# Layer 1's matmuls of 64 rows on two column groups, and all its queries ahead of the rounds

**Profiler page.** The page is one execution under the profiler, slowest core; times in us unless marked ns, Lnnn a source line. Parts: engine busy times, 40 slices in busy tenths (PEclk is TensorE's granted clock), DMA queues, the critical chain, the costliest instruction groups (busy, mean ns, idle before and its releaser), DMA issues.

```text
span 886.8 us, 7577 instructions; the slowest of 8 cores (856.7 to 886.8 us)
## 1 busy us (share of the span) xinstructions
PE 667.3 (75%) x2268; PEld 355.3 (40%) x2268; DVE 496.7 (56%) x1178; ACT 286.1 (32%) x815; POOL 288.4 (33%) x265
## 2 busy tenths in 40 slices
PE   0168999777888777676666666766989769999895
PEld 0157888664435232332222222223877433333131
DVE  0753456444556474756667573434266358586974
ACT  1131123132434343343434242224122135243443
POOL 3020042122433324343334333402025135555670
PEclk9979998677778999999999999996999789999999
DMA  9999997799999999999999999999899969978983
GB/s 259 346 340 286 333 321 244 253 340 334 348 352 355 346 348 344 364 337 353 346 343 346 350 351 347 365 343 327 291 328 383 353 220 341 345 275 298 307 302 126
DMA packets 43273, 285.77 MB, mean 322 GB/s; under 512 B 7584, under 2 KB 7712, under 8 KB 9184
## 3 DMA queue, kind: packets, MB, share of 16 engines
q0 software_dynamic: 29104, 185.36, 60.2%
q1 hardware_dynamic: 13408, 96.74, 32.1%
q10 hardware_dynamic: 720, 3.19, 1.3%
HBM read 305.97 MB, written 1.31 MB: 347 GB/s over the span
## 4 chain that ended last, share of the span: by engine, by line
DMA 44%; PE 32%; DVE 14%; ACT 5%; issue 3%; POOL 0%; SPq 0%; ACTq 0%; POOLq 0%; DVEq 0%; PEldq 0%
DMA gring<-in_uv_dram,idx 21%; DMA gring_mix<-in_uv_dram,idx 17%; PE ps L670 12%; PE ps L499 8%; DVE wring L880 4%; PE ps L621 3%; DVE gring L1083 3%; DMA vec<-in_vecs_dram 3%; DMA wring<-in_in_t_dram 2%; DMA wring<-in_ada_t_dram 2%; PE ps L528 2%; DVE gring_mix L1083 2%; ACT diag L844 1%; PE ps L574 1%; PE ps L593 1%
## 5 line engine op out<-in xcount | busy, mean ns | idle before, releaser
L670 PE MATMUL ps<-gring,diag 128*128 128x512 f32 (+1 forms) x480 | 244.0, 641 | 86.9 <-ACT diag L844 85.6
L1083 DVE CUSTOM_DVE_ANT_0 gring<-gring,h 128x1024 f32<-128x1024 f32 x120 | 146.2, 1224 | 130.3 <-DMA gring<-in_uv_dram,idx 130.0
L442 POOL DMA_INDIRECT gring<-in_uv_dram,idx x120 | 141.0, 1175 | 226.1 <-PE ps L670 160.9
L670 PEld LDWEIGHTS ps<-gring,diag 128*128 128x128 f32 (+1 forms) x480 | 78.8, 180 | 244.5 <-ACT diag L844 153.4
L670 PE MATMUL ps<-gring_mix,diag 128*128 128x512 f32 (+1 forms) x288 | 142.5, 626 | 42.5 <-ACT diag L844 41.9
L880 DVE CUSTOM_DVE_ANT_0 wring<-wring,c_b 128x1024 f32<-128x1024 f32 x96 | 114.5, 1222 | 47.4 <-DMA wring<-in_ada_t_dram 47.1
L838 ACT ACTIVATE act_h<-hid 128x1 f32<-128x1 f32 x192 | 38.7, 202 | 289.9 <-DVE hid L1083 289.7
L1083 DVE CUSTOM_DVE_ANT_0 gring_mix<-gring_mix,h 128x1024 f32<-128x1024 f32 x72 | 88.2, 1225 | 76.3 <-DMA gring_mix<-in_uv_dram,idx 75.7
L442 POOL DMA_INDIRECT gring_mix<-in_uv_dram,idx x72 | 87.1, 1209 | 112.3 <-PE ps L670 102.2
L670 PEld LDWEIGHTS ps<-gring_mix,diag 128*128 128x128 f32 (+1 forms) x288 | 46.3, 176 | 127.8 <-ACT diag L844 79.9
L499 PE MATMUL ps<-hT,wring 128*128 128x128 f32 (+4 forms) x512 | 77.5, 309 | 4.9 <-DMA wring<-in_in_t_dram 1.6
(11 more groups left out here) (140 smaller groups left out, 554.4 us busy)
## 6 DMA issues: line engine op xcount, KB each, us to landing
wring<-in_ada_t_dram SPq DMA_DIRECT2D x48, 1024.0 KB, 12.4
wring<-in_in_t_dram SPq DMA_DIRECT2D x20, 1024.0 KB, 16.1
wring<-in_q_t_dram SPq DMA_DIRECT2D x16, 1024.0 KB, 12.0
wring<-in_out_t_dram SPq DMA_DIRECT2D x8, 1024.0 KB, 12.9
sk<-in_sk_t_dram POOLq DMA_DIRECT2D x2, 1024.0 KB, 21.1
gring<-in_uv_dram,idx POOLq DMA_INDIRECT x120
gring_mix<-in_uv_dram,idx POOLq DMA_INDIRECT x72
xs<-in_x_n_dram ACTq DMA_DIRECT2D x1, 1024.0 KB, 16.0
```

Source lines behind the costliest of these rows:

```text
L442: pool.indirect_dma_start(slot(R)[0:NROW[l]], None, uv, bass.IndirectOffsetOnAxis(ap=idx[0:NROW[l], r:r + 1], axis=0), bounds_check=DEPTH ...
L670: last = mm(ps[0:n_own, half], diag[0:n_row, R % DIAGS, 0:n_own], slot(R)[0:n_row, D + half * 512:D + (half + 1) * 512], start=r == 0, sto ...
L1083: V.tensor_tensor_reduce(slot(R)[0:n_row, 0:D], slot(R)[0:n_row, 0:D], h2[0:n_row], 1.0, 0.0, ALU.mult, ALU.add, hid[0:n_row, r:r + 1]).th ...
```

**Timings so far.**

| | before |
|---|---|
| time, median of 3 runs | 882.34 us (880.54 to 888.0) |
| the profiled execution: its time; span of its slowest core, 2 | 888.57 us; 886.8 us |
| spans of cores 0 to 7 in it | 873.4, 856.7, 886.8, 863.7, 877.8, 862.6, 864.9, 860.8 us |
| PE, DVE, ACT, POOL busy in that span | 75%, 56%, 32%, 33% |
| DMA moved, mean rate | 285.77 MB, 322 GB/s |
| chain that ended last, by engine | DMA 44%, PE 32%, DVE 14%, ACT 5% |
| first gather issued in layer 1, core 2 | 721.43 us |
| moved by core 2's DMA from 720 us on (windows' GB/s times length, summed) | 47.1 MB |
| last gather issued, landed, core 2 | about 864 us, 874.6 us |

**Task.**

```python
D_MODEL, PEER_HEADS, PEER_KEYS, PEER_TOPK, PEER_HALF = 1024, 8, 128, 16, 128

def _peer(x, w_q, sub_keys, u, v):
    q = (xt @ w_q).reshape(T, PEER_HEADS, 2, PEER_HALF)
    s = jnp.einsum('thpd,hpkd->thpk', q, sub_keys).astype(jnp.float32)
    sv, si = lax.top_k(s, PEER_TOPK)
    cand = (sv[:, :, 0, :, None] + sv[:, :, 1, None, :]).reshape(T, PEER_HEADS, PEER_TOPK * PEER_TOPK)
    top, f = lax.top_k(cand, PEER_TOPK)
    i1 = jnp.take_along_axis(si[:, :, 0], f // PEER_TOPK, axis=-1)
    i2 = jnp.take_along_axis(si[:, :, 1], f % PEER_TOPK, axis=-1)
    experts = i1 * PEER_KEYS + i2
    gates = jax.nn.softmax(top, axis=-1)
    # for each token: 8 heads x 16 experts
    h = jax.nn.gelu(jnp.einsum('tkd,td->tk', u[experts], x))
    return jnp.einsum('tk,tkd->td', gates * h, v[experts])

# in a layer:  x = x + gt2 * _peer(h, wq_l, sk_l, u_l, v_l)
```

**Modification.** In layer 1 two heads' query matmuls write rows 0 to 63 and 64 to 127 of one PSUM bank, in turn; one transpose serves both, and each head's scores go to its own 64 rows without a zero-padded sum. In the rounds, the two halves of the sum (512 columns each) go to rows 0 to 63 of one bank and 64 to 127 of the other. All 4 groups are queried ahead of the rounds. In both layers, routing steps of groups from the second on are spread one to a round, where they stood two to a round in the first eight.

```diff
--- before.py
+++ after.py
@@ -64,7 +64,7 @@
 GROUPS = tuple(PH // c for c in COPIES)
 ROUNDS = tuple(TOPK * g for g in GROUPS)
 ROUTE_STEPS = 16
-QUERIED = (4, 2)
+QUERIED = (4, 4)
 
 
 SH1, SC1, GT1, SH2, SC2, GT2 = (KC * i for i in range(6))
 ...
@@ -310,6 +310,11 @@
 
         return 8 + 2 * NBK[l] + 8
 
+    def sums(l, half):
+
+        first = NCT[1] * half if l else 0
+        return ps[first:first + NCT[l], half]
+
     def pj_freed(eng, l, i):
 
         b = i - (8 + 2 * NBK[l])
@@ -367,7 +372,7 @@
             pool.dma_start(pool_blk[:], pool_t[l]).then_inc(mix_ld.sem, 16)
             pool.dma_start(bias[0:NCT[l], :, 0:NKEY[l]], bias_n[l, 0:NCT[l], :, 0:NKEY[l]]).then_inc(bias_ld.sem, 16)
             if l:
-                pool.wait_ge(sc_mm.sem, sc_mm.at(0, PH))
+                pool.wait_ge(sc_mm.sem, sc_mm.at(0, GROUPS[0]))
             pool.dma_start(sk[:].rearrange("p h k -> p (h k)"), sk_t[l]).then_inc(sk_ld.sem, 16)
 
 
@@ -612,47 +617,45 @@
             pe.wait_ge(pool_evac.sem, pool_evac.at(l, 2))
             pe.wait_ge(sk_ld.sem, sk_ld.at(l, 16))
 
-            def queries(h):
-
-                w = weight("q", h)
-                if h >= 2:
-                    pe.wait_ge(pt_evac.sem, pt_evac.at(l, h - 1))
+
+            copies = range(COPIES[l])
+            rows_of = lambda c: slice(c * n_own, (c + 1) * n_own)
+
+            def queries(g):
+
+                w = [weight("q", COPIES[l] * g + c) for c in copies]
+                if g >= 2:
+                    pe.wait_ge(pt_evac.sem, pt_evac.at(l, g - 1))
                 for k in range(KC):
-                    last = mm(ps[0:n_own, 4 + h % 2, 0:2 * P], h2T[:, k, 0:n_own], w[:, k], start=k == 0, stop=k == KC - 1)
+                    for c in copies:
+                        last = mm(ps[rows_of(c), 4 + g % 2, 0:2 * P], h2T[:, k, 0:n_own], w[c][:, k],
+                                  start=k == 0, stop=k == KC - 1)
                 last.then_inc(pq_mm.sem, 1)
-                pe.wait_ge(pq_mm.sem, pq_mm.at(l, h + 1))
-                pe.sem_inc(w_used.sem, 1)
-
-            def turned(h):
-
-                pe.wait_ge(pq_evac.sem, pq_evac.at(l, h + 1))
-                place = ident[0:n_own, 0:n_row]
-                if COPIES[l] > 1:
-                    skip = (COPIES[l] - 1 - h % COPIES[l]) * n_own
-                    place = const("shift")[0:n_own, skip:skip + n_row]
+                pe.wait_ge(pq_mm.sem, pq_mm.at(l, g + 1))
+                pe.sem_inc(w_used.sem, COPIES[l])
+
+            def turned(g):
+
+                pe.wait_ge(pq_evac.sem, pq_evac.at(l, g + 1))
                 for q in range(2):
-                    last = mm(ps[:, 4 + h % 2, (2 + q) * P:(2 + q) * P + n_row], pq[0:n_own, h % 2, q * P:(q + 1) * P], place,
-                              start=True, stop=True)
+                    last = turn(ps[:, 4 + g % 2, (2 + q) * P:(2 + q) * P + n_row], pq[0:n_row, g % 2, q * P:(q + 1) * P],
+                                ident[0:n_row, 0:n_row])
                 last.then_inc(pt_mm.sem, 1)
 
             def scores(g):
 
-                pe.wait_ge(pt_evac.sem, pt_evac.at(l, COPIES[l] * (g + 1)))
+                pe.wait_ge(pt_evac.sem, pt_evac.at(l, g + 1))
                 if g >= 2:
                     pe.wait_ge(sc_evac.sem, sc_evac.at(l, g - 1))
                 for q in range(2):
-                    for c in range(COPIES[l]):
-                        h = COPIES[l] * g + c
-                        last = mm(ps[0:n_row, 2 + g % 2, q * NK:(q + 1) * NK], pqT[:, h % 2, q, 0:n_row], sk[:, 2 * h + q],
-                                  start=c == 0, stop=c == COPIES[l] - 1)
+                    for c in copies:
+                        last = mm(ps[rows_of(c), 2 + g % 2, q * NK:(q + 1) * NK], pqT[:, g % 2, q, rows_of(c)],
+                                  sk[:, 2 * (COPIES[l] * g + c) + q], start=True, stop=True)
                 last.then_inc(sc_mm.sem, 1)
 
             for g in range(QUERIED[l]):
-                heads = range(COPIES[l] * g, COPIES[l] * (g + 1))
-                for h in heads:
-                    queries(h)
-                for h in heads:
-                    turned(h)
+                queries(g)
+                turned(g)
                 scores(g)
                 if g == 0:
 
@@ -667,17 +670,16 @@
                 R = rnd(l, r)
                 pe.wait_ge(diag_rdy.sem, R + 1)
                 for half in range(2):
-                    last = mm(ps[0:n_own, half], diag[0:n_row, R % DIAGS, 0:n_own],
+                    last = mm(sums(l, half), diag[0:n_row, R % DIAGS, 0:n_own],
                               slot(R)[0:n_row, D + half * 512:D + (half + 1) * 512],
                               start=r == 0, stop=r == ROUNDS[l] - 1)
                 last.then_inc(v_mm.sem, 1)
                 g, s = divmod(r, TOPK)
                 if g + QUERIED[l] < GROUPS[l]:
-                    first = COPIES[l] * (g + QUERIED[l])
-                    if s in QUERY_AT[l]:
-                        queries(first + QUERY_AT[l].index(s))
-                    if s in TURN_AT[l]:
-                        turned(first + TURN_AT[l].index(s))
+                    if s == QUERY_AT:
+                        queries(g + QUERIED[l])
+                    if s == TURN_AT:
+                        turned(g + QUERIED[l])
                     if s == SCORE_AT:
                         scores(g + QUERIED[l])
                 if r == GATE_ROW_AT[l]:
 ...
@@ -1082,9 +1080,8 @@
                 dve.wait_ge(g_ld[R % GR].sem, 16 * (R // GR + 1))
                 V.tensor_tensor_reduce(slot(R)[0:n_row, 0:D], slot(R)[0:n_row, 0:D], h2[0:n_row], 1.0, 0.0,
                                        ALU.mult, ALU.add, hid[0:n_row, r:r + 1]).then_inc(u_dot.sem, 1)
-                if g + 1 < GROUPS[l]:
-                    for step in STEPS_AT.get(s, ()):
-                        routing_step(l, g + 1, step)
+                for group, step in STEPS_AT[l].get(r, ()):
+                    routing_step(l, group, step)
                 if r in ADA_AT[l]:
                     modulate(*later[ADA_AT[l].index(r)])
                     if r == ADA_AT[l][-1] and l + 1 < DEPTH:
@@ -1097,7 +1094,9 @@
             dve.wait_ge(gt_evac.sem, gt_evac.at(l, 2))
             for half in range(2):
                 cols = slice(half * 512, (half + 1) * 512)
-                V.tensor_tensor(xs[0:n_own, 1, cols], ps[0:n_own, half], gt2_row[0:n_own, cols], ALU.mult).then_inc(out_g.sem, 1)
+                first = NCT[1] * half if l else 0
+                V.tensor_tensor(xs[0:n_own, 1, cols], sums(l, half), gt2_row[first:first + n_own, cols], ALU.mult) \
+                    .then_inc(out_g.sem, 1)
             for half in range(2):
                 cols = slice(half * 512, (half + 1) * 512)
                 dve.wait_ge(out_g.sem, out_g.at(l, half + 1))
@@ -1120,9 +1119,16 @@
 
 
 
-STEPS_AT = {s: (2 * s, 2 * s + 1) for s in range(ROUTE_STEPS // 2)}
+
+
+STEPS_AT = tuple({} for _ in range(DEPTH))
+for _l in range(DEPTH):
+    for _g in range(1, GROUPS[_l]):
+        for _s in range(ROUTE_STEPS):
+            _r = _s // 2 if _g == 1 else TOPK * (_g - 1) - 8 + _s
+            STEPS_AT[_l].setdefault(_r, []).append((_g, _s))
 EXP_AT = 5
-QUERY_AT, TURN_AT, SCORE_AT = ((4,), (3, 9)), ((7,), (6, 12)), 14
+QUERY_AT, TURN_AT, SCORE_AT = 4, 7, 14
 ADA_AT = (tuple(range(20, 20 + 7 * 12, 7)), tuple(range(40, 48)))
 GATE_ROW_AT = (20, 50)
 H2_BANKS = (2, 3, 6, 7)
 ...
```

More of the change, by code:

```diff
@@ L76 @@
 NCONST = 0
-for _name, _n in (("ident", P), ("pair", NCT[1]), ("shift", 3 * NCT[1]), ("sel0", NBK[0] * NSEG[0]),
+for _name, _n in (("ident", P), ("pair", NCT[1]), ("sel0", NBK[0] * NSEG[0]),
                   ("sel1", NSEG[1]), ("own1", NCT[1]), ("rows0", NCT[0]), ("back0", NCT[0]), ("rows1", NCT[1]), ("mask0", NSEG[0]), ("mask1", NSEG[1]), ("rcnt0", 2 * NCT[0]), ("rcnt1", 2 * NCT[1]),
@@ L787, in _, with query_out, turned_out @@
                   scale=gs[:, l, 1, k:k + 1], bias=mods[:, l, SH2 + k:SH2 + k + 1]).then_inc(h2a_evac.sem, 1)
[L789 to L802, removed]
+            def query_out(g):
+                act.wait_ge(pq_mm.sem, pq_mm.at(l, g + 1))
+                if g >= 2:
+                    act.wait_ge(pt_mm.sem, pt_mm.at(l, g - 1))
+                nc.scalar.copy(pq[0:n_row, g % 2], ps[0:n_row, 4 + g % 2, 0:2 * P]).then_inc(pq_evac.sem, 1)
+            def turned_out(g):
+                act.wait_ge(pt_mm.sem, pt_mm.at(l, g + 1))
+                if g >= 2:
+                    act.wait_ge(sc_mm.sem, sc_mm.at(l, g - 1))
+                nc.scalar.copy(pqT[:, g % 2, :, 0:n_row],
+                               ps[:, 4 + g % 2, 2 * P:4 * P].rearrange("p (q n) -> p q n", q=2)[:, :, 0:n_row]) \
                     .then_inc(pt_evac.sem, 1)
@@ L815, in _ @@
             for g in range(QUERIED[l]):
[L816 to L823, removed]
+                query_out(g)
+                if g == 1 + l:
+                    gate_exp(0)
+                    table(ACT.Gelu_apprx_tanh)
```

(6 more changed lines are left out.)

**Effect.** Change in run time: -1.6%.

| | before | after |
|---|---|---|
| time, median of 10 runs each | 888.58 us (878.93 to 917.5) | 873.95 us (864.67 to 894.28) |
| ratio, 95% interval | 1 | 0.9837 (0.9767 to 0.9908) |
| profiled execution: time; span of the slowest core | 888.57; 886.8 us (core 2) | 869.71; 867.9 us (core 0) |

A forecast was written before the change was run, and what follows sets the result against it. The prediction took core 2 to be bound by transfers once TensorE's time halved: 10 us saved there plus 3.5 us of earlier start make 13.5 us, from 882 to 869 us, range 861 to 879.

The forecast's parts named there:

- Two column groups would run side by side: Layer 1's TensorE matmuls: overlap removes half of PE's time; without it the time stays near 882 us, perhaps 878.
- The first gather 3.5 us sooner, from the first pair's queries: Ahead of layer 1's first gather: a head's queries take 3.6 us, so the first pair saves 3 to 4 us.
- Transfers bind core 2 then, 10 us less than before: Core 2 from 720 us on: 47.1 MB at 340 GB/s is 138 us, allowed 145, against 155 before.
- A round's sum, four matmul records of 1.93 us, would take about 1 us: Layer 1's rounds on TensorE: a round's four matmuls fall from 1.93 us to about 1 on two column groups.
- The four heads moved ahead of the rounds would cost 7 us where TensorE idles 7 us anyway: Layer 1: four heads' queries, 14.5 us, leave the rounds and cost 7 us ahead of them, in PE's idle time.
- The slower case that the prediction named: Column-group matmuls each run longer, eight heads delay the first sum over 15 us, kernel 893 us; slower by over 1%: 0.07.
- The latent cores' floor: Core 6, with DMA share 1.00 at 341 GB/s, has little to win; its end at 864.9 us is the floor.
- The prediction's sum: Whole kernel: 10 us from core 2's transfers plus 3.5 us of earlier start, 13.5 us, from 882 to about 869.

**Why the prediction was right, and which step was not.**

**The cause.** Before, TensorE had about 40 us of work in each of the first two groups of 16 rounds of layer 1 on the context cores (cores 0, 2 and 4), whose gathers need 33 us at 340 GB/s. The change brings that below 33, so the gathers run near full rate (the DMA share from 60 to 80 us behind the first gather rose from 0.77 to 0.95 on core 2) and the cores end with their transfers. It also shortens the lead-in, the way from the first matmul on the second norm's output to the first gather of layer 1, by 4.0 us. From the first gather to the end these three cores took 164.5 us before and 152.7 after (means). The table has these numbers for the kernels that were run, except the one with a pair's heads one after the other, which is told below. Each has one trace, and its three cores differ by up to 3 us.

| | TensorE, us per 16 rounds in the first two groups | first gather to end | lead-in | ratio |
|---|---|---|---|---|
| before | 40 | 164.5 | 26.8 | 1 |
| changed, sums back on one group and queries back in the rounds: paired queries and scores stay | 36 | 156.4 | 21.7 | 0.9869 (0.9759 to 0.9978) |
| before, with the sums on two column groups | 27 to 41 | 157.1 | 26.8 | 0.9915 (0.9879 to 0.9951) |
| changed, sums back on one group | 31 | 154.8 | 22.6 | 0.9892 (0.9843 to 0.9941) |
| changed, queries back in the rounds | 22 to 37 | 153.4 | 22.5 | 0.9864 (0.9828 to 0.9899) |
| changed | 17 to 32 | 152.7 | 22.8 | 0.9837 (0.9767 to 0.9908) |

The second column is added up from the durations of one sum (1.93 us on one column group, 1.08 to 2.0 on two), one head's or pair's queries (3.47 or 3.6 us), its transposes and scores; ranges are those of the clock. Where it is 33 or less, little more is gained. Counting lead-in and stretch together, the kernel with paired heads has 13.2 us of the 15.8, and the sums by themselves bring 7.4; they overlap, because both buy the same slack. The 13.2 us hang on a trace from a chip on which the kernel before took 894 us and not 882, and the row of the paired queries also keeps layer 0's routing steps one to a round; that was not undone by itself.

TensorE's work reached the transfers in two ways, and how the 12 us divide between them was not measured. One is the ring slot, which is gathered anew only when TensorE has added its rows up: these waits of POOL fell on core 2 from 39.8 to 26.8 us. The other is VectorE, which stood still until TensorE had made the scores of groups 2 and 3, with the dot products of the rounds behind them: 8.9, 9.9 and 9.8 us on cores 0, 2 and 4 before, 0.9 to 2.4 us in the second and third row of the table, none in the last three. The second way explains better than the sum of TensorE's work why those two rows are alike, with TensorE busy 18 to 19 us of 20 on core 2 from 740 to 800 us in one and 14 to 15 in the other. The sums alone, with layer 0 as before, have a ratio that their stretches account for (7.4 us of 882 is 0.9916), so nothing asks for a gain in layer 0, and the lead-in began at 688.1 us before and at 688.6 after (means of the three cores), but a gain below some 3 us is not excluded.

**Two column groups would run side by side: right.** The prediction assumed it, since nothing in the kernel before shows it. In the changed kernel two heads' 32 matmul records take 3.63 us, where one head's 16 took 3.65. The overlap has a condition that it did not name: with a pair's 8 matmuls of one head ahead of the 8 of the other instead of alternating, a pair took 6.2 us and the kernel gave up most of its gain (ratio 0.9952, 0.9903 to 1.0).

**The first gather 3.5 us sooner, from the first pair's queries: right.** The lead-in went from 26.8 to 22.8 us. The first two heads' queries took 9.1 to 9.9 us on cores 0, 2 and 4 before and 5.9 to 6.6 as a pair after, 3.1 us less on average; the transposes and scores behind it are 0.7 and 0.5 us shorter on core 2.

**Transfers bind core 2 then, 10 us less than before: right in kind and nearly in size.** The stretch from first gather to end fell by 12.0 us on core 2. The prediction divided the bytes by 340 GB/s, 138 us, and allowed 145 up to the last landing; from the first gather's issue to the last landing it took 153.2 us before and 141.0 after. Of the 7 us that it left for VectorE's work and the filling of the ring some are there: from 800 to 820 us VectorE is busy 19.79 us of 20 and DMA is at 0.89, where an adaLN product of 1.14 us stands behind each dot product of 1.14. It did not name VectorE's waits for scores, 9.9 us on this core before, which went with the same change.

**A round's sum, four matmul records of 1.93 us, would take about 1 us: the step that failed.** They take 1.08 us at 2.4 GHz but 1.98 us at 1.2 GHz, and the granted clock on core 2 was 0.66 to 0.91 of full speed from 740 to 820 us, where it had been 1.00 with TensorE busy 19 us of 20. On core 6 it was 0.5 in several windows. So TensorE's time did not halve: on core 2 it fell from 19 to 12 or 14 us of 20. By the Trainium skill ("TensorE: Matmul & The Clock Gate", What's actually happening) the gate has two states, 1.2 and 2.4 GHz, and follows how busy TensorE has lately been; the two durations agree. That this did no visible harm is argued from two numbers: even 2.0 us is under the 2.1 us that a round's transfer takes. With the sums put back on one column group the clock was 1.00 in five of core 2's six windows of 20 us from 720 to 840 us (0.91 in the sixth), a round took 1.93 us, and the stretch was 2.1 us longer, not shorter. Whether a full clock together with two column groups would bring more was not tried.

**The four heads moved ahead of the rounds would cost 7 us where TensorE idles 7 us anyway: wrong, but cheap.** The first sum came 13 to 14 us behind the first gather on the three cores instead of 8; the last two pairs took 3.5 and 6.0 us on core 2, the second in part at half the clock, with copies, transposes and scores around them. The ring's 8 slots hold 17 us of transfers. Where the sum came at 12.8 us (cores 0 and 4) the DMA share stayed at 0.99 to 1.00 from 720 to 740 us; where it came at 14.1 us (core 2) the share was 0.56 to 0.74 from 728 to 734 us, about 2 us of transfers. At 21.7 us, with a pair's heads one after the other, the DMA rate on core 2 fell to 219 GB/s for 20 us, and the stretch took 6.4 us more. The slower case that the prediction named, the heads holding up the first sum by over 15 us, is this mechanism, and two column groups at once kept it away.

**The latent cores' floor: right enough.** Core 6 was held to have little to win. It went from 864.9 to 860.3 us: 5.0 us from the lead-in, 2.2 from the stretch, less 2.6 us of a later start. All cores now end between 852 and 868 us, where they ended between 857 and 887. A context core still ended last in 11 of 12 executions, so the latent cores were a floor near by and not the limit.

**The size.** The prediction's sum was 13.5 us (869 of 882.34, 0.985); the ratio of 0.9837 is 14.4 us, the two stretches 15.8. Its 10 us came from the bytes and the DMA rate, not from how much shorter a sum becomes, and this is why the missed halving hardly shows. In part that is luck: the halved sums, with which the prediction began, are only one of three parts that relieve TensorE in the rounds, and putting them back costs 2.1 us of the stretch.

**What to carry to other kernels.**

When one engine's work per group stands above the transfers' time per group, price a change by how far it brings that engine under the transfers, not by the time that it takes off the engine: here the kernel with about 4 us off 40 already had most of the gain, all the rest brought little, and parts that each look like the cause can replace one another. Look too at what else waits for the loaded engine: here VectorE stood still for its scores. Matmuls of 64 rows are worth pairing on two column groups, with the two heads' instructions alternating in the program. Work may be put ahead of a gathered loop almost for free as long as the first release of a slot comes well before the ring is full.

**What the runs showed of the hardware that was not expected.**

- Two column groups with all 128 rows in the contraction, in float32, overlap fully when they alternate: 32 records in 3.63 us, against 16 in 3.65. Both groups have the same stationary operand (the tokens) and each a moving one of its own (a head's weight tile). One head after the other they take 6.1 to 6.3 us, still less than 7.3. A round's sum gained less, 1.93 to 1.08 us at the same clock.
- With the sums packed on two column groups TensorE was granted a lower clock. On core 2 from 740 to 820 us it went from 1.00 to between 0.66 and 0.91, and with the sums alone put back on one group it was 0.91 to 1.00. A round's sum took 1.08 us in one round and 1.98 in another, and 1.98 at half the clock is what it took before (1.93) at full clock.
- Core 2's DMA ran at 352 and 357 GB/s in its best windows of 20 us in layer 1, at a share of 1.00, and core 6's at 331 to 347 from 680 to 840 us, at shares of 0.98 to 1.00.
